# Moving four modulation chunks from the leading input chunks into attention

### Which function is being tuned?

```python
def trunk_layer(x, cond, rope, ctx_cache, p):
    mod = (silu(cond) @ p['w_mod'] + p['b_mod']).reshape(cond.shape[0], 1, 6, D)   # w_mod: 1024 x 6144 for each layer
    sh1, sc1, g1, sh2, sc2, g2 = [mod[:, :, i] for i in range(6)]
    h = x * (1 + sc1) + sh1
    mixed, ckv, kpe = token_mixers(h, rope, ctx_cache, p)      # h @ w_in, gMLP | Hyena | latent attention, @ w_out
    x = layer_norm(ALPHA * x + g1 * mixed, p['ln1_g'], p['ln1_b'])
    h = x * (1 + sc2) + sh2
    x = layer_norm(ALPHA * x + g2 * hier_moe(h, p), p['ln2_g'], p['ln2_b'])
    return x, ckv, kpe
```

### What was edited?

The number of modulation chunks behind input chunks 0 and 1 goes from four to two each. The four chunks so taken out are not dropped: all later ones move up in the order, so `MOD_LATE` holds sixteen chunks instead of twelve, and the five steps of `late` take 3, 3, 3, 3 and 4 chunks instead of 2, 2, 3, 2 and 3. The order of the stream, the slots and the waits of `ring_plan()` follow from it.

```diff
 MOD_START = [(0, i) for i in range(MOD_GROUP)]
 MOD_REST = [(g, i) for g in range(1, 6) for i in range(MOD_GROUP)]
-AFTER_IN = (4, 4, 4, 4, 4, 4, 2, 2)
+AFTER_IN = (2, 2, 4, 4, 4, 4, 2, 2)
 FILL = [MOD_REST[sum(AFTER_IN[:c]):sum(AFTER_IN[:c + 1])] for c in range(len(IN_CHUNKS))]
 MOD_LATE = MOD_REST[sum(AFTER_IN):]
 LATE_STEPS = 5
```

### Where does the old version spend its time?

One profiled execution on the slowest core, in us unless ns is written; L12 is line 12 of the kernel. 1 busy time (PEld: TensorE's weight loads), 2 busy tenths in 40 slices (PEclk: granted clock), 3 DMA queues, 4 the chain that ended last, 5 costly groups with the idle time before them and its releaser, 6 DMA issues.

```text
span 1032.3 us, 15222 instructions
## 1 busy us (share of the span) xinstructions
PE 948.7 (92%) x5840; PEld 514.5 (50%) x5840; DVE 555.6 (54%) x1279; ACT 340.1 (33%) x723; POOL 81.9 (8%) x86
## 2 busy tenths in 40 slices
PE   4899998999989999989999998799998999998992
PEld 1575586664554444434446668555464443443431
DVE  5614315686784353543478444587584355453468
ACT  2211013372223443333343212355123443433431
POOL 0250000100300000000007000000120000000000
PEclk9899999999999999999999999999999999999996
DMA  9977999704099999999968224010369899999981
GB/s 308 421 310 327 421 385 404 267 21 163 6 403 386 376 421 421 421 419 421 419 234 348 64 71 172 9 62 26 159 245 422 339 422 421 421 421 420 420 361 63
DMA packets 47507, 305.03 MB, mean 295 GB/s; under 512 B 5971, under 2 KB 6228, under 8 KB 14644
## 3 DMA queue, kind: packets, MB, share of 16 engines
q1 hardware_dynamic: 40524, 275.67, 65.5%
q0 software_dynamic: 6208, 26.06, 6.8%
q10 hardware_dynamic: 688, 2.17, 0.7%
HBM read 298.93 MB, written 4.95 MB: 294 GB/s over the span
## 4 chain that ended last, share of the span: by engine, by line
PE 71%; DVE 13%; DMA 12%; issue 2%; ACT 1%; DVEq 1%; SPq 0%; ACTq 0%
PE bank L1094 17%; PE bank L971 8%; PE bank L805 6%; PE bank L1073 6%; PE bank L1201 5%; DMA ring<-in_moe_gate_up 4%; PE bank L784 4%; DMA ring<-in_w_mod 4%; PE bank L816 3%; DMA ring<-in_moe_down 3%; PE bank L699 3%; PE bank L914 2%; PE bank L857 2%; PE bank L681 2%; DVE x L2220 2%
## 5 line engine op out<-in xcount | busy, mean ns | idle before, releaser
L971 PE MATMUL bank<-ring,act_t 128*128 128x512 f32 x192 | 84.5, 594 | 0.0
L1544 ACT ACTIVATE arena<-bank 128x384 f32<-128x384 f32 x64 | 31.4, 490 | 138.3 <-PE bank L1073 138.2
L1073 PE MATMUL bank<-sel,h_hi 128*128 128x384 f32 x192 | 69.2, 360 | 3.6 <-DVE sel L2138 3.6
L1094 PE MATMUL bank<-ring,arena 128*32 128x512 f32 x480 | 59.9, 617 | 10.0 <-DVE act_t L2176 5.3
L1073 PE MATMUL bank<-sel,h_lo 128*128 128x384 f32 x192 | 64.8, 337 | 0.0
L971 PEld LDWEIGHTS bank<-ring,act_t 128*128 128x128 f32 x192 | 35.7, 190 | 42.7 <-issue 42.7
L1073 PEld LDWEIGHTS bank<-sel,h_hi 128*128 128x128 f32 x192 | 36.0, 187 | 36.7 <-issue 30.6
L805 PE MATMUL bank<-act_t,ring 128*128 128x384 f32 x160 | 52.3, 487 | 0.0
L1094 PE MATMUL bank<-arena 128*32 128x512 f32 x384 | 47.8, 599 | 3.3 <-DVE arena L2170 3.3
L1201 PE MATMUL bank<-y_hi,selT 128*128 128x512 f32 x108 | 46.8, 433 | 0.0
L784 PE MATMUL bank<-ring,act_t 128*128 128x256 f32 x192 | 44.1, 392 | 2.5 <-DVE act_t L1777 2.5
(11 more groups left out here) (360 smaller groups left out, 1770.0 us busy)
## 6 DMA issues: line engine op xcount, KB each, us to landing
ring<-in_moe_gate_up SPq DMA_DIRECT2D x60, 1024.0 KB, 11.0
region_k<-in_moe_gate_up SPq DMA_DIRECT2D x40, 1024.0 KB, 10.7
ring<-in_w_mod SPq DMA_DIRECT2D x33, 1024.0 KB, 9.2
ring<-in_moe_down SPq DMA_DIRECT2D x32, 1024.0 KB, 12.0
arena<-in_moe_down SPq DMA_DIRECT2D x28, 1024.0 KB, 11.5
arena<-in_moe_gate_up SPq DMA_DIRECT2D x16, 1024.0 KB, 11.3
ring<-in_w_in SPq DMA_DIRECT2D x9, 1024.0 KB, 13.5
ring<-in_w_out SPq DMA_DIRECT2D x8, 1024.0 KB, 5.0
```

Source lines behind the costliest of these rows:

```text
L971: mm = pe.matmul(ps[2 * t + half][:, :], act_t[:, 2 * c + k, t * P:(t + 1) * P], w[:, k, half * 512:(half + 1) * 512], start=(c == 0 and k ...
L1073: mm = pe.matmul(ps[gather_bank(o, k)][:, 0:TOK], src[:, t, k * P:(k + 1) * P], sel[:, t, :, :].rearrange("p v n -> p (v n)"), start=(t == ...
L1094: return pe.matmul(out[r, :], stationary[:, r], moving, start=start, stop=stop, tile_position=(0, UNIT * j), skip_group_check=True)
L1544: act.activation(xg[:, first:first + VISITS, k, :], ps[gather_bank(o, k)][:, 0:TOK].rearrange("p (v n) -> p v n", n=P), ACT.Copy)\
```

### How fast was the old version?

| what | us |
|---|---|
| median of 3 runs | 1035.97 (1033.86 to 1036.98) |
| profiled execution, its own time | 1034.15 |
| profiled execution, span of the trace | 1032.3 |
| PE busy | 948.7 (92% of the span) |
| DVE busy | 555.6 (54%) |
| ACT busy | 340.1 (33%) |
| mean granted TensorE clock | 0.982 of full speed |
| PE wait for the first column tiles (L784 <- L1777), from 45 to 246 us | 1.9 |
| PE wait for input chunk 2 (L805 <- DMA), same stretch | 1.3 |

### Faster or slower?

New time over old: 1.011, so slower.

The changed kernel takes 1047.78 us (median of 4 runs, 1046.29 to 1052.46) against 1036.15 us of the kernel before in the same set (4 runs, 1033.86 to 1036.98): ratio 1.011, 95% interval 1.0078 to 1.0142, so it is slower by 11.6 us. On a second chip the ratio was 1.0098 (1.0062 to 1.0134). The span of the profiled execution is 1046.6 us.

What follows compares the result with a forecast made beforehand. The prediction took TensorE as the limit, with the stream of weight chunks only just ahead of it. Its terms, -3.6 + 1.7 + 3.6 + 0.8 = +2.5 us, gave 1038.5 us, range 1035.2 to 1042.0 us.

Steps and rivals of the forecast that it cites:

- its likeliest outcome: Whole kernel: time within 0.3% of before, chance 0.51; slower by over 0.3% had 0.41, faster 0.08.
- The moved products cost 3.6 us wherever they stand: TensorE: four modulation chunks, 0.90 us each, are moved into attention, none removed; -3.6 us ahead, +3.6 us in attention.
- The wait for input chunk 2 grows from 1.3 to 3.0 us: Leading part: the third input chunk's load into region_k takes 4.80 us, two chunks cover 1.8 us; only about 1.9 us saved.
- the sum: Whole kernel: -3.6 + 1.7 + 3.6 + 0.8 = +2.5 us, with everything behind following TensorE.
- No new wait until the last input chunk: Behind the leading part: point products and loads keep their order, so the same thin margins and no new wait.
- The four-slot ring must turn faster: Attention: chunks, 6.64 us after their slot came free, were already waited for, 0.89 us; 0.8 us including the group's sum.
- the sum of a group: Attention: groups of eight now also end inside a step, so the 0.52 us wait at L1830 grows to about 1 us.
- Hardly any of attention's waits is filled: Attention: most of the 3.86 us waits for VectorE and ScalarE results that only begin after products behind the filler.

### Why was the prediction wrong?

The forecast was 1038.5 us, +2.5 us, with a range up to 1042.0 us; measured were 1047.8 us, +11.6 us (+9.8 us on a second chip). The direction was right, though its likeliest outcome was a change within 0.3%; the size was not, and the range missed.

The main cause: with sixteen chunks instead of twelve in attention, TensorE waits there for chunks that have not landed, and runs at the lower clock behind the long waits. In the trace the stretch from the last input products to the first query grew from 43.02 to 52.73 us: 3.6 us of moved products, 4.0 us of idle time, about 1.5 us of products at the lower clock and 0.6 us that the waits cost by splitting runs of products.

The chunks were late because their loads moved with them, 4 MB into a stretch in which the DMA engines were busy 0.91 of the time already; by the 414 GB/s that they reach there this is an estimated 10 us of loading for 3.6 us of products. Two things of the kernel left no room for it. With four slots the DMA engines ran at 191 GB/s only from 151 to 154 us, ahead of the waits. And from then to 182 us, when they were full, they had two gate rows of 512 KB to bring in as well (the rows that gate layer 0's mixed output). With the same sixteen chunks, but a fifth slot kept open and the gate rows loaded later, no wait for a chunk was left, the stretch took 45.86 us and the kernel 1.0024 times the time before (0.9997 to 1.0052) instead of 1.0098 to 1.011; the same two edits on the kernel before gave 1.0004 (0.9974 to 1.0034). Loading the gate rows later alone gave 1.0034 (1.0006 to 1.0062), with waits for chunks of 2.9 us where the changed kernel had 4.5 to 5.3, and a stretch of 50.17 us. So by the middle of these intervals more than half of the lost time came back with the gate rows alone. The further share of the slot shows in the trace and is not resolved in the time, and what the slot would do without moving the gate rows could not be seen, as they lie in it.

Point by point:

- *The moved products cost 3.6 us wherever they stand.* Right: the change gives TensorE no less to do.
- *The wait for input chunk 2 grows from 1.3 to 3.0 us, so 1.9 us comes off ahead of attention.* The wait was right, 2.98 us. What came off was 0.3 us in one trace, and in another the stretch was 1.3 us longer. The missing term is the clock behind the wait: the 32 products took 12.04 and 13.55 us instead of 10.59, 1.5 and 3.0 us for which the sum had nothing.
- *No new wait until the last input chunk.* Right for this change. It holds only as the chunks were moved beyond that point: with the four put behind the last two input chunks instead, TensorE waited 0.80, 0.29 and 2.08 us there, and the kernel took 1.0071 times the time before.
- *The four-slot ring must turn faster; 0.8 us for this and for the sum of a group.* This is the step that failed. The mechanism was named and mis-sized: the term measured 6.1 us, the growth of the stretch by 9.71 us less the 3.6 us of moved products. Of these, 4.0 us are idle time, 1.5 us the lower clock behind it and 0.6 us split runs. From the release of a slot to the landing of its chunk I had 6.64 us, and in the changed kernel it was 9.59 us, because the three slots of a step come free within 3 us, their loads queue, and the gate rows queue with them. Of the 0.8 us about 0.5 us were the group's sum, so some 0.3 us were left for the ring, worked out from no row. The sum took TensorE for the limit and counted the products of the four chunks, but not their 4 MB of loads; the DMA engines were full from 154 to 182 us while TensorE waited. It had no term for the clock either.
- *Hardly any of attention's waits is filled.* Right: the waits for VectorE and ScalarE of 1.3, 0.7 and 0.4 us stand as before. The wait for the group's sum, expected at about 1 us, is 0.9 us with the fifth slot, where no wait for a chunk hides it.

The Trainium skill, "TensorE: Matmul & The Clock Gate", section "HAM oscillation — how this bites in real kernels", describes a kernel whose products run at the lower clock after each wait for a load. The trace agrees for the long waits: PE busy 1.25 of 4 us, then a granted clock of 0.63. Behind waits of 0.57 and 0.77 us the clock held, at 1.07 us for a chunk.

The Trainium skill, "Perfetto Trace Analysis", section "Optimization Strategy", says that gaps that come back on an engine that should be saturated can mean too few buffers for the next tile. The trace agrees: five waits for chunks, 5.3 us, with four slots; three, 2.9 us, with four slots and the gate rows later; none with five slots and the gate rows later.

### What carries over to other kernels?

Work that is moved into waits takes its loads along, and they can weigh more than the work: here about 2.5 us of loading for 0.9 us of products a chunk. Ask when the slots that these loads need come free and what else lies in the queue, not only whether the mean bandwidth suffices. A burst of three chunks from a ring of four leaves one chunk in hand, and the rest arrive a whole queue later, here 9.6 us. Waits of 2 to 3 us on TensorE can cost more than their length: where the clock fell behind one or two of them, the products took 1.5 to 3.0 us longer in the two traces of the changed kernel.

### What did the runs show that was not expected?

A wait that stays the same need not cost the same. At the wait of 1.8 us for the probabilities of the last head pair (L943) the kernel before kept its clock. The kernel before with a fifth slot and later gate rows, whose queries do the same work, lost part of it. Windows of the kernel before:

```profile
232.00:236.00 4.00, 2.19 (x22) 1.73 (x23) 3.30 (x12) 3.26 (x10) 0.00 (x0) 1.00 0.03 6
236.00:240.00 4.00, 4.00 (x15) 1.65 (x11) 3.86 (x5) 0.49 (x1) 0.00 (x0) 1.00 0.00 0
```

and of the other kernel, where this wait comes 2.6 us earlier (it ends at 231.25 instead of 233.82 us):

```profile
228.00:232.00 4.00, 2.19 (x14) 1.64 (x13) 2.59 (x9) 3.02 (x10) 0.00 (x0) 0.92 0.01 2
232.00:236.00 4.00, 4.00 (x23) 2.40 (x22) 3.93 (x6) 1.52 (x3) 0.00 (x0) 0.66 0.01 4
```

The same 2.19 us of products in 4 us, and a clock of 1.00 behind it in one and 0.66 in the other; the stretch of queries is 49.83 and 51.46 us. The wait is 1.81 us in all eight traces; the stretch is 49.83 or 49.84 us in five of them, and 51.46 to 51.49 us in three. That dips come and go like this would fit the spread of the kernel before itself, 1032.72 to 1044.19 us in 11 runs on one chip; the runs do not show that it is the whole of it.
